# Shorter attention units, merges that begin with the gate chunk, and output transposes that wait for no word from VectorE

## The chip, the cores and the metric

The kernel runs on one core of one Trainium2 chip. Its engines are TensorE (PE, with PEld for the loads of its stationary operand), VectorE (DVE), ScalarE (ACT), GpSimd (POOL) and SyncE (SP), which issues the DMAs. The metric is the time of one execution on the device in microseconds; lower is better.

## The reference

Two layers of a hybrid backbone over 384 tokens of width 1024: one tile of 128 context tokens and two tiles of latent tokens. Every layer normalises its input, projects it, runs three token mixers (retention, differential attention, gated delta rule), merges them, projects the merged rows, and ends with an expert layer. The parts that the change touches:

```python
def attend(qblk):                                   # differential attention, per head
    s = jnp.einsum('bqhpd,bkhpd->bhpqk', qblk, k).astype(F32) * scale
    p = jax.nn.softmax(s, axis=-1)                  # two maps, p = 0 and 1
    wts = p[:, :, 0] - lam * p[:, :, 1]
    return jnp.einsum('bhqk,bkhe->bqhe', wts.astype(v.dtype), v)

merged = jnp.einsum('blnw,nwd->blnd', branches, lw['w_branch'])
gates = jax.nn.sigmoid(m_g.reshape(B, L, N_BRANCH, D_MODEL))   # m_g: columns of h @ w_in
m = jnp.sum(gates * merged, axis=2) @ lw['w_out']
```

Context tokens see 128 keys, latent tokens 384 (their own 256 and 128 from a cache). All values are float32.

## The kernel before

A layer is a row of stages, each a block in which every engine has its own program; all engines meet at a block's end. The loop over the two layers is a loop on the chip. Each mixer is followed by a merge, so there are three merges in a layer, and the output projection follows the third.

**How a matrix product is made.** `pe_project` multiplies in float32 quality with rounded operands: features and weights are split into a high and a low part, and three matmuls (high x high, low x high, high x low) are added in a PSUM bank. Weights come in chunks of 1024 x 512, issued by SP as four DMAs of 512 KB into one of two ring slots. ScalarE rounds a chunk tile by tile into `weights_high`, which holds four tiles (`act_high`, line 265), GpSimd subtracts (line 293), and TensorE follows: 8 weight tiles x 3 token tiles x 3 matmuls = 72 matmuls a chunk (lines 317 to 321). A semaphore counts the low parts, another the high tiles that are free again. After each chunk TensorE drains and frees the ring slot.

**A merge** (`stage_merge`) has four chunks: gate columns 0 to 511, branch columns 0 to 511, then both for columns 512 to 1023. TensorE runs them as a loop of two passes (gate and branch). The gate product needs the layer's features, which are there already; the branch product needs the mixer's output H, transposed. Before all else TensorE transposes H (24 blocks of 128 x 128, line 350) into banks 0 to 5, ScalarE copies each bank rounded (line 366), and VectorE writes the low part (line 372). TensorE waits for a word from VectorE (`ready`) before the transposes and for all six low parts before the first product. The products write banks 0 to 2 (gate) and 3 to 5 (branch). ScalarE takes the sigmoid of the gate banks (line 1726), VectorE multiplies and adds.

**The output projection** (`stage_out`) begins in the same way, with the merged rows; its first chunk has been loaded by the stage before.

**The attention** (`stage_diff`) has 24 units a layer: 8 narrow ones (128 keys) for the context tile, then 16 wide ones (384 keys). A unit u goes through the engines so:

- TensorE: two score products (line 1030), later the transposes of the weights (line 1041) and the product with V (line 1054), in the order scores(u+2), transposes(u), product(u-1).
- VectorE: two row maxima of the scores (line 975), times -scale (line 977); after the exponentials the reciprocals of the two row sums (line 990), the second times -lambda (line 991), the second map scaled (line 993), the weights as first map times its reciprocal plus that (line 996); then the maxima of unit u+2, and the copy of output u-1 (line 982).
- ScalarE: the two exponentials with row sums (line 928), a copy of the transposed weights (line 948), squares of the output for the norm that follows (line 652).

After every third unit, eight times, TensorE computes a piece of the layer's modulation rows (line 430) and VectorE adds its four partial sums (lines 441, 442).

Of the kernel before, what the change touches and what calls it, by code (L numbers as in the profile page):

```python
# [11 lines left out]
ALU = mybir.AluOpType  # L12
# [133 lines left out]
def build(nc, I, O, debug=None):  # L146
    ctx = ExitStack()
    with ctx:
# [118 lines left out]
        def act_split(act, s, base, chunks, use, more=False, loop=True):  # L267
# [75 lines left out]
        def pe_transpose_tokens(pe, src, ready, turned):  # L343

            for t in range(TILES):
                pe.wait_ge(ready, t + 1)
# [12 lines left out]
        def act_turned_high(act, dst, s, full=False):  # L359
            for n in range(2 * TILES):  # L360
# [5 lines left out]
                nc.scalar.activation(features_view(dst, n), PS[n].rearrange("p (k n) -> p k n", k=4), ACT.Copy)\  # L366
                    .then_inc(s["turned_high"], 1)

        def dve_turned_low(dve, high, low, s, banks=range(2 * TILES)):
            for n in banks:  # L370
                dve.wait_ge(s["turned_high"], n + 1)
                nc.vector.tensor_tensor(features_view(low, n), PS[n].rearrange("p (k n) -> p k n", k=4),
                                        features_view(high, n).bitcast(F32), ALU.subtract).then_inc(s["turned_low"], 1)
# [495 lines left out]
        def stage_diff(l):  # L869
# [16 lines left out]
            LSUM, NLAM = SM[:, 608:610], SM[:, 610:611]  # L886
            COLS = SM[:, 640:664]
# [7 lines left out]
            with nc.Block(no_gpsimd_drain=True) as block:  # L895
# [15 lines left out]
                def _(act):  # L911
                    for n in range(2 * D_HEADS):
# [6 lines left out]
                        nc.scalar.activation((KTT if isk else QT)[:, h, :], PS[n % 4][:, 0:w], ACT.Copy).then_inc(s["copied"], 1)  # L919

                    def exps(u):
                        t, h = units[u]
                        a, b = span(t)
                        act.wait_ge(s["maxes"], u + 1)
                        if u >= 2:
                            act.wait_ge(s["weights"], u - 1)
                        for p in range(2):
                            ins = nc.scalar.activation(PP[:, u % 2, p, 0:b - a], PS[4 + 2 * (u % 2) + p][:, 0:b - a],
                                                       ACT.Exp, bias=MX[:, u, p:p + 1], scale=scale,
                                                       accum_out=SS[:, u, p:p + 1])  # L930
# [25 lines left out]
                def _(dve):  # L956
# [13 lines left out]
                    def maxes(u):  # L970
# [15 lines left out]
                    for u in range(U):  # L986
# [3 lines left out]
                        c.link(nc.vector.reciprocal(SS[:, u, :], SS[:, u, :]))  # L990
                        c.link(nc.vector.tensor_tensor(SS[:, u, 1:2], SS[:, u, 1:2], NLAM, ALU.mult))
# [4 lines left out]
                        nc.vector.scalar_tensor_tensor(WW[:, u % 2, 0:b - a], pp[:, 0, 0:b - a], SS[:, u, 0:1],  # L996
                                                       pp[:, 1, 0:b - a], ALU.mult, ALU.add).then_inc(s["weights"], 1)
# [682 lines left out]
        def stage_merge(l, n_branch, ahead):  # L1680

            s = signals(STREAM + "gate_banks_free branch_banks_free done"
                        " turned turned_high turned_low ready gate used chain ahead small")
# [3 lines left out]
            chunks = D // CHUNK  # L1687
            col = COL_GATES + n_branch * D
            with nc.Block(no_gpsimd_drain=True) as block:
# [783 lines left out]
```

## Time and profile before

| what | us |
|---|---|
| median of 3 runs (4624.5 to 4637.73) | 4626.7 |
| the profiled execution | 4621.84 |
| its span, first to last instruction | 4620.0 |
| TensorE busy in the span | 3935.6 (85%) |
| VectorE busy | 2747.9 (59%) |
| ScalarE busy | 1552.8 (34%) |
| GpSimd busy | 1693.3 (37%) |

The shares are averages over stages with different limits, so what a change in one stage is worth is read in that stage. In a timeline a row has start and duration in us, the engine, the line of the kernel, what is written and read, and in brackets how long the engine was idle before and what ended that. Durations of neighbours overlap a little, since an instruction starts before the one ahead of it has written its last value; the distance from start to start is the cost. The granted clock of TensorE is a share of 2.4 GHz: 0.5 is 1.2 GHz, 1.0 is 2.4.

### The profile page before, as it was taken

To read this page: it belongs to the slowest core of one execution; us is meant where nothing else is said; L and a number is where in the kernel's file an instruction comes from. 1 tells how busy PE (TensorE), PEld (TensorE's weight loads), DVE (VectorE), ACT (ScalarE), POOL (GpSimd) and SP (SyncE) were. 2 spreads that over 40 slices of the span, in tenths; PEclk is the share of its full clock that TensorE was granted. 3 is DMA by queue.
4 is the path that set the end of the run, shared out by engine and by line. 5 is a ranking of instruction groups with operands and counts; after the bars stand their busy time and mean duration, and the time that the engine had idled before them with its cause. 6 is when DMAs were issued, how large, how long until landed. Compare 5 with 4: busy or idle time off the path is not lost. (4 is left out here: it accounts for less than half of the span.)

```text
span 4620.0 us, 62027 instructions
## 1 busy us (share of the span) xinstructions
PE 3935.6 (85%) x20616; PEld 3269.5 (71%) x20616; DVE 2747.9 (59%) x5936; ACT 1552.8 (34%) x3206; POOL 1693.3 (37%) x1392
## 2 busy tenths in 40 slices
PE   5788798787889979999867887987877899799998
PEld 3567487566688868888645665875666888688876
DVE  3212646564268976668932135565643688766698
ACT  2334433222331282224423344332223313722244
POOL 2245154333433303344432441533433333043453
PEclk7899798897989999999978998988888999999999
DMA  5333232001328829999753332310012388399997
GB/s 199 120 119 111 92 116 78 6 6 37 123 96 302 319 103 352 354 351 370 295 181 119 119 120 101 111 65 5 6 55 106 106 324 294 121 357 353 356 372 275
DMA packets 335078, 819.39 MB, mean 177 GB/s; under 512 B 29548, under 2 KB 109500, under 8 KB 332732
## 3 DMA queue, kind: packets, MB, share of 16 engines
q1 hardware_dynamic: 258772, 530.74, 32.5%
q0 software_dynamic: 73728, 268.47, 15.5%
q10 hardware_dynamic: 2304, 16.78, 0.9%
q8 instruction: 142, 2.33, 0.2%
q14 instruction: 132, 1.08, 0.1%
HBM read 791.15 MB, written 24.74 MB: 177 GB/s over the span
## 5 line engine op out<-in xcount | busy, mean ns | idle before, releaser
L293 POOL TENSOR_TENSOR weight_ring_low<-weight_ring,weights_high 128x512 fp32r<-128x512 f32 x608 | 800.6, 1321 | 1271.2 <-ACT weights_high L265 1270.6
L2065 PE MATMUL bank<-work,weight_ring 128*128 128x256 f32 x4096 | 905.1, 379 | 1.6 <-ACT gates_z L2165 1.6
L2065 PEld LDWEIGHTS bank<-work,weight_ring 128*128 128x128 f32 x4096 | 777.1, 190 | 111.3 <-issue 1.9
L265 ACT ACTIVATE weights_high<-weight_ring 128x512 fp32r<-128x512 f32 x608 | 378.7, 631 | 800.8 <-PE bank L318 547.7
L317 PE MATMUL bank<-weights_high,h_features_high 128*128 128x512 f32 x960 | 385.2, 401 | 52.0 <-POOL weight_ring_low L293 34.1
L2081 PE MATMUL bank<-expert_low,expert_gates_split 128*128 128x512 f32 x1024 | 401.2, 392 | 0.0
L318 PE MATMUL bank<-weights_high,h_features_low 128*128 128x512 f32 x960 | 380.7, 397 | 0.0
L321 PE MATMUL bank<-weight_ring_low,h_features_high 128*128 128x512 f32 x960 | 380.2, 396 | 0.0
L317 PEld LDWEIGHTS bank<-weights_high,h_features_high 128*128 128x128 f32 x960 | 184.7, 192 | 105.3 <-POOL weight_ring_low L293 60.4
L2337 DVE TENSOR_TENSOR expert_gates_split<-work,expert_gates_split 128x256 fp32r<-128x256 f32 x256 | 108.8, 425 | 244.9 <-ACT expert_gates_split L2151 240.5
L2143 ACT ACTIVATE expert_high<-weight_ring 128x1024 fp32r<-128x1024 f32 x128 | 134.5, 1052 | 352.9 <-DMA weight_ring<-in_peer_v_dram 343.9
L334 PE MATMUL bank<-h_features_high,weights_high 128*128 128x384 f32 x640 | 219.9, 344 | 20.3 <-POOL weight_ring_low L293 10.1
L2080 PE MATMUL bank<-expert_high,expert_gates_split 128*128 128x512 f32 x512 | 216.1, 422 | 19.8 <-DVE expert_low L2331 15.2
L2081 PEld LDWEIGHTS bank<-expert_low,expert_gates_split 128*128 128x128 f32 x1024 | 193.6, 189 | 36.1
L2080 PE MATMUL bank<-h_features_high,expert_gates_split 128*128 128x512 f32 x512 | 214.1, 418 | 5.3 <-DVE expert_gates_split L2337 5.3
L335 PE MATMUL bank<-h_features_low,weights_high 128*128 128x384 f32 x640 | 217.4, 340 | 0.0
L338 PE MATMUL bank<-h_features_high,weight_ring_low 128*128 128x384 f32 x640 | 217.3, 339 | 0.0
L321 PEld LDWEIGHTS bank<-weight_ring_low,h_features_high 128*128 128x128 f32 x960 | 184.3, 192 | 39.6
L318 PEld LDWEIGHTS bank<-weights_high,h_features_low 128*128 128x128 f32 x960 | 184.7, 192 | 37.7
L2143 ACT ACTIVATE h_features_high<-weight_ring 128x1024 fp32r<-128x1024 f32 x128 | 134.6, 1052 | 219.5 <-DMA weight_ring<-in_peer_v_dram 204.1
L2134 ACT ACTIVATE work<-bank 128x512 f32<-128x512 f32 x128 | 75.3, 588 | 389.7 <-PE bank L2065 389.7
L2082 PE MATMUL bank<-expert_high,expert_gates_split 128*128 128x512 f32 x512 | 201.5, 393 | 0.0
(405 smaller groups left out, 8267.7 us busy)
## 6 DMA issues: line engine op xcount, KB each, us to landing
weight_ring<-in_peer_u_columns_dram SPq DMA_DIRECT2D x256, 512.0 KB, 6.3
weight_ring<-in_peer_v_dram SPq DMA_DIRECT2D x256, 512.0 KB, 5.7
weight_ring<-in_w_in_dram SPq DMA_DIRECT2D x208, 512.0 KB, 5.3
weight_ring<-in_w_mod_dram SPq DMA_DIRECT2D x32, 1024.0 KB, 5.2
weight_ring<-in_w_branch_dram SPq DMA_DIRECT2D x48, 512.0 KB, 6.7
weight_ring<-in_w_mod_dram SPq DMA_DIRECT2D x32, 512.0 KB, 6.1
weight_ring<-in_peer_wq_dram SPq DMA_DIRECT2D x32, 512.0 KB, 5.8
merged<-gate_matrix_rest SPq DMA_DIRECT2D x32, 512.0 KB, 8.4
```

Source lines behind the costliest of these rows:

```text
L265: nc.scalar.activation(WH[:, k % HIGHS, :], RW[:, j, k, :], ACT.Copy).then_inc(s["high"], 1)
L293: ops.tensor_tensor(RWL[:, j, k, :], RW[:, j, k, :], WH[:, k % HIGHS, :].bitcast(F32), ALU.subtract)\
L317: nc.tensor.matmul(PS[3 * j + t], xh[:, k, rows], WH[:, k % HIGHS, :], start=(k == 0), stop=False)
L318: mm = nc.tensor.matmul(PS[3 * j + t], xl[:, k, rows], WH[:, k % HIGHS, :], start=False, stop=False)
L321: mm = nc.tensor.matmul(PS[3 * j + t], xh[:, k, rows], RWL[:, j, k, :], start=False, stop=(k == KT - 1))
L334: nc.tensor.matmul(out, WH[:, k % HIGHS, cols], HTH[:, k, :], start=(k == 0), stop=False)
L335: mm = nc.tensor.matmul(out, WH[:, k % HIGHS, cols], HTL[:, k, :], start=False, stop=False)
L338: mm = nc.tensor.matmul(out, RWL[:, j, k, cols], HTH[:, k, :], start=False, stop=(k == KT - 1))
L2065: mm = nc.tensor.matmul(PS[4 + p % 2][:, b * DENSE:(b + 1) * DENSE], UR[:, q % RB, k * P:(k + 1) * P], HTF[:, k, :], start=(k == 0), stop= ...
L2080: nc.tensor.matmul(out, wh, hi[:, cs], start=(n == 0), stop=False)
L2081: nc.tensor.matmul(out, wh, lo[:, cs], start=False, stop=False)
L2143: nc.scalar.activation(VHI[n % 4], UR[:, q % RB, :], ACT.Copy).then_inc(s["v_high"], 1)
```

## The change

In the attention the second map is not scaled any more. The weights are the second map times (-lambda x first sum / second sum) plus the first map, and the copy of the output multiplies by the first map's reciprocal. Q is scaled by -scale when it is copied to its transposed place, so that the scores come negated: the row minimum is at once the bias of the exponential, and each of the two exponentials waits for its own minimum. On VectorE a wide unit before:

```order
L990 RECIPROCAL small<-small 128x2 [waits stage1_18]
L991 TENSOR_TENSOR small<-small 128x1 [waits stage1_8]
L993 TENSOR_SCALAR weight_ring<-weight_ring,small 128x384 [waits stage1_8]
L996 SCALAR_TENSOR_TENSOR weight_ring<-weight_ring,small 128x384 [waits stage1_20,stage1_8]
L975 TENSOR_REDUCE small<-bank 128x1 [waits stage1_16]
L975 TENSOR_REDUCE small<-bank 128x1
L977 TENSOR_SCALAR small<-small 128x2 [waits stage1_8]
L982 COPY h_tokens<-bank 128x128 [waits stage1_22]
```

and the same unit now:

```order
L994 RECIPROCAL small<-small 128x2 [waits stage1_18]
L995 SCALAR_TENSOR_TENSOR small<-small 128x1 [waits stage1_8]
L1000 SCALAR_TENSOR_TENSOR weight_ring<-weight_ring,small 128x384 [waits stage1_20,stage1_8]
L979 TENSOR_REDUCE small<-bank 128x1 [waits stage1_16]
L979 TENSOR_REDUCE small<-bank 128x1
L985 TENSOR_SCALAR h_tokens<-bank,small 128x128 [waits stage1_22]
```

Two instructions are gone, one over the 384 columns and one over two columns, and the copy has a factor.

In a merge five of the six banks are transposed first, into banks 3 to 7, and the gate product no longer waits for them. The sixth is transposed into bank 6 between the first gate product and the first branch product. The loop over two passes is written out on TensorE. How TensorE opens a merge (the first of a layer) before:

```order
L350 MATMUL bank0<-triangles,h_tokens 128x128 [waits stage2_18]
L350 MATMUL bank0<-triangles,h_tokens 128x128 x3
L350 MATMUL bank1<-triangles,h_tokens 128x128 x4
...
L350 MATMUL bank5<-triangles,h_tokens 128x128 x4
L308 UNCONDITIONAL_BRANCH [waits stage2_17]
L308 ISA
L313 ISA [waits stage2_12]
L317 MATMUL bank0<-weights_high_51,h_features_high 128x512 [waits stage2_3]
```

and now, up to the begin of the branch product:

```order
L1718 MATMUL bank3<-triangles,h_tokens 128x128 x4
...
L1718 MATMUL bank7<-triangles,h_tokens 128x128 x4
L1730 MATMUL bank0<-weights_high_51,h_features_high 128x512 [waits stage2_3,stage2_12]
...
L1734 MATMUL bank2<-weight_ring_low_50,h_features_high 128x512
L1718 MATMUL bank6<-triangles,h_tokens 128x128 [waits stage2_17]
L1718 MATMUL bank6<-triangles,h_tokens 128x128 x3
L1730 MATMUL bank3<-weights_high_51,branch_features_high_52 128x512 [waits stage2_3,stage2_17,stage2_13]
```

The waits for VectorE's word (stage2_18) and for the low parts (stage2_17) have left the opening; the second stands now at the sixth bank and at the branch product. On ScalarE the opening of that merge before:

```order
L366 ACTIVATE branch_features_high<-bank 128x4x128 [waits stage2_15] x6
L265 ACTIVATE weights_high<-weight_ring 128x512 [waits stage2_2,stage2_4]
...
L265 ACTIVATE weights_high<-weight_ring 128x512 [waits stage2_2]
L1726 ACT_TABLE_LOAD [waits stage2_14]
L1726 ACTIVATE work<-bank 128x512 [waits stage2_20]
```

and now:

```order
L265 ACTIVATE weights_high<-weight_ring 128x512 [waits stage2_2,stage2_4]
L265 ACTIVATE weights_high<-weight_ring 128x512 [waits stage2_2]
L265 ACTIVATE weights_high<-weight_ring 128x512 [waits stage2_2,stage2_5]
L265 ACTIVATE weights_high<-weight_ring 128x512 [waits stage2_2]
L368 ACTIVATE branch_features_high<-bank 128x4x128 [waits stage2_15] x5
L265 ACTIVATE weights_high<-weight_ring 128x512 [waits stage2_2,stage2_6]
...
L368 ACTIVATE branch_features_high<-bank 128x4x128 [waits stage2_15]
L1764 ACT_TABLE_LOAD [waits stage2_14]
L1764 ACTIVATE work<-bank 128x512 [waits stage2_19]
```

Four weight tiles are rounded before the first five copies; the sixth copy stands ahead of the first sigmoid. In merge and output projection TensorE no longer waits for `ready`. The diff, cut:

```diff
         def act_split(act, s, base, chunks, use, more=False, loop=True, begun=lambda: None):
...
             if base == 0:
                 act_high(act, s, 0, 0, 0, range(HIGHS))
+            begun()
...
@@ stage_diff
+            RR = SM[:, 664:712].rearrange("p (u a) -> p u a", a=2)
...
-                        nc.scalar.activation((KTT if isk else QT)[:, h, :], PS[n % 4][:, 0:w], ACT.Copy).then_inc(s["copied"], 1)
+                        nc.scalar.activation((KTT if isk else QT)[:, h, :], PS[n % 4][:, 0:w], ACT.Copy,
+                                             scale=1.0 if isk else -scale).then_inc(s["copied"], 1)
...
-                            c.mark(nc.vector.tensor_reduce(MX[:, u, p:p + 1], PS[4 + 2 * (u % 2) + p][:, 0:b - a], AX, ALU.max))
-                        c.sync()
-                        nc.vector.tensor_scalar(MX[:, u, :], MX[:, u, :], -scale, None, ALU.mult).then_inc(s["maxes"], 1)
+                            nc.vector.tensor_reduce(MX[:, u, p:p + 1], PS[4 + 2 * (u % 2) + p][:, 0:b - a], AX, ALU.min)\
+                                .then_inc(s["maxes"], 1)
...
-                        nc.vector.tensor_copy(H[:, t, h * P:(h + 1) * P], PS[2][:, 0:P]).then_inc(s["ocopy"], 1)
+                        nc.vector.tensor_scalar(H[:, t, h * P:(h + 1) * P], PS[2][:, 0:P], RR[:, u, 0:1], None, ALU.mult)\
+                            .then_inc(s["ocopy"], 1)
...
-                        c.link(nc.vector.tensor_scalar(pp[:, 1, 0:b - a], pp[:, 1, 0:b - a], SS[:, u, 1:2], None, ALU.mult))
...
@@ stage_merge, TensorE
-                    pe_transpose_tokens(pe, H, s["ready"], s["turned"])
-                    pe.wait_ge(s["turned_low"], 2 * TILES)
-                    pe_project(pe, s, ((HTH, HTL), (OTH, OTL)), 2 * chunks, 0,
-                               lambda i, j: (s["branch_banks_free" if j else "gate_banks_free"], i + 1), s["done"])
...
+                    for n in range(late):
+                        turn(n)
+                    for i in range(chunks):
+                        product(i, 0, HTH, HTL)
+                        if i == 0:
+                            pe.wait_ge(s["turned_low"], 4)
+                            turn(late)
+                        product(i, 1, OTH, OTL)
...
@@ stage_merge, ScalarE
-                    act_turned_high(act, OTH, s)
...
+                        if i == 0:
+                            act_turned_high(act, OTH, s, tiles=(late,), banks=turn_banks)
...
+                    act_split(act, s, 0, 2 * chunks, use,
+                              begun=lambda: act_turned_high(act, OTH, s, tiles=range(late), banks=turn_banks))
...
@@ stage_out, TensorE
-                    pe_transpose_tokens(pe, MACC, s["ready"], s["turned"])
+                    pe_transpose_tokens(pe, MACC, None, s["turned"])
```

`turn(n)` transposes four blocks into bank (3, 4, 5, 6, 7, 6)[n], `late` is 5, and `product` is the body of `pe_project` for one chunk, with a wait for the fifth and the sixth low part before the first branch product's first and fifth weight tile.

## Rows read from the trace of the kernel before

**Rows 1.** The page's first line.

```profile
span 4620.0 us, 62027 instructions
```

**Rows 2.** Busy time by engine over the wide units; column order: PE, PEld, DVE, ACT, POOL.

```profile
476.00:541.00 65.00, 46.50 (x308) 27.94 (x306) 53.37 (x159) 33.36 (x123) 0.00 (x0) 0.87 0.22 72
```

**Rows 3.** Timeline of VectorE, one plain wide unit: start, duration, line, tiles, [idle before].

```profile
506.37 0.15 DVE L990 RECIPROCAL small<-small 128x2 f32<-128x2 f32 x1
...
506.76 0.42 DVE L993 TENSOR_SCALAR weight_ring<-weight_ring,small 128x384 f32<-128x384 f32 x1
507.21 0.62 DVE L996 SCALAR_TENSOR_TENSOR weight_ring<-weight_ring,small 128x384 f32<-128x384 f32 x1
507.75 1.02 DVE L975 TENSOR_REDUCE small<-bank 128x1 f32<-128x384 f32 x2
...
509.14 0.29 DVE L982 COPY h_tokens<-bank 128x128 f32<-128x128 f32 x1 [0.17 <-PE bank L1054]
509.35 0.15 DVE L990 RECIPROCAL small<-small 128x2 f32<-128x2 f32 x1
```

**Rows 4.** Timeline, the second merge opens: TensorE, weights' issue, ScalarE, first matmul.

```profile
549.27 5.37 PE L350 MATMUL bank<-triangles,h_tokens 128*128 128x128 f32 x24 [9.78 <-DVEq L224]
549.32 2.06 SPq L235 DMA_DIRECT2D weight_ring<-in_w_in_dram  x4
...
555.16 2.17 ACT L265 ACTIVATE weights_high<-weight_ring 128x512 fp32r<-128x512 f32 x4
...
557.18 0.50 PE L317 MATMUL bank<-weights_high,h_features_high 128*128 128x512 f32 x1 [2.55 <-POOL weight_ring_low L293]
```

**Rows 5.** DMA issues, first quarter in that merge; the last column is us to landing.

```profile
weight_ring<-in_w_in_dram SPq DMA_DIRECT2D x1, 512.0 KB, 3.8
```

**Rows 6.** Timeline, a wide unit at the slow clock: transposes on TensorE, copy on VectorE.

```profile
488.42 0.90 PE L1041 MATMUL bank<-triangles,weight_ring 128*128 128x128 f32 x3 [0.24 <-DVE weight_ring L996]
...
490.47 0.29 DVE L982 COPY h_tokens<-bank 128x128 f32<-128x128 f32 x1 [0.96 <-PE bank L1054]
```

**Rows 7.** Timeline of VectorE, a wide unit with a modulation piece.

```profile
503.26 1.01 DVE L975 TENSOR_REDUCE small<-bank 128x1 f32<-128x384 f32 x2
...
504.38 1.30 DVE L441 TENSOR_TENSOR gdn_states<-gdn_states,bank 2x256 f32<-2x256 f32 x3
```

**Rows 8.** Timeline of VectorE, a narrow unit: scaling, weights, copy.

```profile
468.23 0.28 DVE L993 TENSOR_SCALAR weight_ring<-weight_ring,small 128x128 f32<-128x128 f32 x1
468.55 0.35 DVE L996 SCALAR_TENSOR_TENSOR weight_ring<-weight_ring,small 128x128 f32<-128x128 f32 x1
...
469.89 0.29 DVE L982 COPY h_tokens<-bank 128x128 f32<-128x128 f32 x1 [0.39 <-PE bank L1054]
```

**Rows 9.** Timeline, the fifth merge opens: weights' issue, first rounded weight tiles.

```profile
2848.99 2.05 SPq L235 DMA_DIRECT2D weight_ring<-in_w_in_dram  x4
...
2853.93 2.20 ACT L265 ACTIVATE weights_high<-weight_ring 128x512 fp32r<-128x512 f32 x4
```

**Rows 10.** Timeline of TensorE in that second merge: between products, at the loop's edge.

```profile
574.81 0.39 PE L318 MATMUL bank<-weights_high,h_features_low 128*128 128x512 f32 x1
575.04 0.39 PE L321 MATMUL bank<-weight_ring_low,h_features_high 128*128 128x512 f32 x1
575.67 0.49 PE L317 MATMUL bank<-weights_high,branch_features_high 128*128 128x512 f32 x1 [0.24 <-issue]
...
591.89 0.39 PE L321 MATMUL bank<-weight_ring_low,branch_features_high 128*128 128x512 f32 x1
593.14 0.39 PE L317 MATMUL bank<-weights_high,h_features_high 128*128 128x512 f32 x1 [0.86 <-issue]
```

**Rows 11.** Timeline of TensorE, two matmuls at the slow clock, same merge.

```profile
558.48 0.63 PE L321 MATMUL bank<-weight_ring_low,h_features_high 128*128 128x512 f32 x1
558.90 0.63 PE L317 MATMUL bank<-weights_high,h_features_high 128*128 128x512 f32 x1
```

**Rows 12.** VectorE's clearing of semaphores as the output projection begins: duration min/median/max in ns.

```profile
L224 DVEq EVENT_SEMAPHORE_RANGE_CLEAR  x1: 402/402/402, 1213.2 to 1213.2; - x1
```

More of the change, by code:

```diff
@@ L265, in act_high, with act_split @@
                 nc.scalar.activation(WH[:, k % HIGHS, :], RW[:, j, k, :], ACT.Copy).then_inc(s["high"], 1)
-        def act_split(act, s, base, chunks, use, more=False, loop=True):
+        def act_split(act, s, base, chunks, use, more=False, loop=True, begun=lambda: None):
             def pair(i, last):
@@ L345, in pe_transpose_tokens @@
             for t in range(TILES):
-                pe.wait_ge(ready, t + 1)
+                if ready is not None:
+                    pe.wait_ge(ready, t + 1)
                 for b in range(2):
@@ L357, in build, with act_turned_high @@
         HTF = BIG[:, 0:KT * DEC_SEQ].rearrange("p (k n) -> p k n", k=KT)
-        def act_turned_high(act, dst, s, full=False):
-            for n in range(2 * TILES):
+        def act_turned_high(act, dst, s, full=False, tiles=range(2 * TILES), banks=range(2 * TILES)):
+            for n in tiles:
                 act.wait_ge(s["turned"], n + 1)
@@ L365, in act_turned_high, with dve_turned_low @@
                                          ACT.Copy)
-                nc.scalar.activation(features_view(dst, n), PS[n].rearrange("p (k n) -> p k n", k=4), ACT.Copy)\
+                nc.scalar.activation(features_view(dst, n), PS[banks[n]].rearrange("p (k n) -> p k n", k=4), ACT.Copy)\
                     .then_inc(s["turned_high"], 1)
-        def dve_turned_low(dve, high, low, s, banks=range(2 * TILES)):
-            for n in banks:
+        def dve_turned_low(dve, high, low, s, tiles=range(2 * TILES), banks=range(2 * TILES)):
+            for n in tiles:
                 dve.wait_ge(s["turned_high"], n + 1)
-                nc.vector.tensor_tensor(features_view(low, n), PS[n].rearrange("p (k n) -> p k n", k=4),
+                nc.vector.tensor_tensor(features_view(low, n), PS[banks[n]].rearrange("p (k n) -> p k n", k=4),
                                         features_view(high, n).bitcast(F32), ALU.subtract).then_inc(s["turned_low"], 1)
@@ L923, in exps @@
                         a, b = span(t)
-                        act.wait_ge(s["maxes"], u + 1)
                         if u >= 2:
@@ L1682, in stage_merge @@
             s = signals(STREAM + "gate_banks_free branch_banks_free done"
-                        " turned turned_high turned_low ready gate used chain ahead small")
+                        " turned turned_high turned_low gate used chain ahead small")
             GT = BIG[:, 0:TILES * CHUNK].rearrange("p (t n) -> p t n", t=TILES)
@@ L1687, in stage_merge @@
             chunks = D // CHUNK
+            turn_banks = (3, 4, 5, 6, 7, 6)
+            late = 2 * TILES - 1
             col = COL_GATES + n_branch * D
@@ L1705, in _, with turn, product @@
                     pe_start(pe, s)
-                    pe_transpose_tokens(pe, H, s["ready"], s["turned"])
-                    pe.wait_ge(s["turned_low"], 2 * TILES)
-                    pe_project(pe, s, ((HTH, HTL), (OTH, OTL)), 2 * chunks, 0,
-                               lambda i, j: (s["branch_banks_free" if j else "gate_banks_free"], i + 1), s["done"])
+                    def turn(n):
+                        t, b = divmod(n, 2)
+                        for k in range(4):
+                            kk = 4 * b + k
+                            mm = nc.tensor.transpose(PS[turn_banks[n]][:, k * P:(k + 1) * P], H[:, t, kk * P:(kk + 1) * P], ID)
+                        mm.then_inc(s["turned"], 1)
+                    def product(i, j, xh, xl):
+                        pe.wait_ge(s["branch_banks_free" if j else "gate_banks_free"], i + 1)
+                        for k in range(KT):
+                            if j and i == 0 and k in (0, 4):
+                                pe.wait_ge(s["turned_low"], late + k // 4)
+                            pe.wait_ge(s["low"], KT * (2 * i + j) + k + 1)
+                            for t in range(TILES):
+                                rows, out = slice(t * P, (t + 1) * P), PS[3 * j + t]
+                                nc.tensor.matmul(out, xh[:, k, rows], WH[:, k % HIGHS, :], start=(k == 0), stop=False)
+                                mm = nc.tensor.matmul(out, xl[:, k, rows], WH[:, k % HIGHS, :], start=False, stop=False)
+                                if t == TILES - 1:
+                                    mm.then_inc(s["high_free"], 1)
+                                mm = nc.tensor.matmul(out, xh[:, k, rows], RWL[:, j, k, :], start=False, stop=(k == KT - 1))
+                                if k == KT - 1:
+                                    mm.then_inc(s["done"], 1)
+                        pe.drain().then_inc(s["free"], 1)
+                    for n in range(late):
[6 more added lines that the diff above has]
+                        product(i, 1, OTH, OTL)
                 @block.gpsimd
```

19 lines of the change are left out of this document (9 added, 10 removed).

## The prediction

> **What bounds the kernel now.** I read the page first: one core, a span of 4620.0 us [rows 1]. It is the sum of stages that run one after the other, with all engines meeting at the end of each, so a gain counts where it shortens the chain of one stage. The change touches three kinds of stage in each of two layers: one differential attention, three merges, one output projection. I looked at each by its timeline.
>
> In the attention, the reader should follow VectorE from one unit (one head of one token tile) to the next. During the 16 wide units of a layer (384 keys) VectorE is busy 53.37 of 65.00 us and TensorE 46.50, at a mean granted clock of 0.87 [rows 2]. A plain wide unit lasts 2.98 us, from reciprocal to reciprocal (506.37 to 509.35), with no idle but 0.17 us before the output copy, which waits for TensorE's product with V [rows 3]. So the loop is: reciprocal, lambda product, scaling of the second map, weights, then TensorE's transposes and product, then the copy. The two row maxima and their negation run beside TensorE's part.
>
> In a merge, TensorE transposes H for 5.37 us, ScalarE copies six banks, and only then rounds the first four weight tiles (555.16); the first matmul follows at 557.18, 2.02 us later [rows 4]. The weights were issued at 549.32, and the first quarter lands 3.8 us after its issue [rows 4, 5]. So the first weights lie there from 553.12 while ScalarE still copies transposes.
>
> **Attention, plain wide units.** The change removes the scaling of the second map. Its slot, from its start to that of the weights, is 507.21 - 506.76 = 0.45 us, and it stands on the loop [rows 3]. The negation goes too, but the copy waits for TensorE after it, so it is worth nothing here. After the edit the unit is 2.98 - 0.45 = 2.53 us. What is late next is the same TensorE part: 509.14 - 507.75 = 1.39 us from weights to copy. The copy becomes a multiplication by a column and the small product one with two factors; the trace has neither in this form. The nearest rows are the copy itself and the scaling of 384 columns, 0.29 and 0.42 us [rows 3]. I take no change; the upper end is 0.13 us more in each unit, 6 us over 48 units, the lower end zero because the same columns still come from the same bank. ScalarE's exponentials can start after the first of two minima instead of after both and the negation; ScalarE isn't the one waited for, so I count nothing.
>
> A layer has 8 plain wide units whose copy is late by TensorE's chain in this way: 8 x 0.45 = 3.6 us. Two more run while TensorE is slow: there its transposes waited only 0.24 us for the weights and the copy waited 0.96 us for TensorE [rows 6]. There TensorE is the bound, and 2 x 0.24 = 0.5 us is all that can come.
>
> **Units with a modulation piece.** After every third unit VectorE adds four partial sums and nothing waits for TensorE, so both removals count: the scaling's 0.45, and of the 1.12 us from the first reduction to the first sum (503.26 to 504.38) what is over the pair's own slot. The pair takes 1.01 us, so 0.11 us is left, or up to 0.2 with the overlap that neighbours show [rows 7]. I take 0.6 together; 5 such wide units give 3.0 us a layer.
>
> **The 8 narrow units (128 keys).** The scaling's slot is 468.55 - 468.23 = 0.32 us, and the copy waits 0.39 us for TensorE, so the chain is the same [rows 8]. Six of the 8 gain it: 1.9 us. The two with a modulation piece wait for TensorE's pieces and gain nothing.
>
> Attention together: (3.6 + 0.5 + 3.0 + 1.9) x 2 layers = 18.0 us.
>
> **Merges, the opening.** ScalarE now rounds four weight tiles before it touches the transposes, so the first matmul comes after the landing plus the same 2.02 us. In the merge of rows 4 that is 555.16 - 553.12 = 2.0 us earlier. In the fifth merge the clock rose sooner, ScalarE was ready at 2853.93, and the landing is 2848.99 + 3.8 = 2852.79: 1.1 us [rows 4, 9]. The six give 2.1, 2.0, 1.3, 2.1, 1.1 and 1.6, 10.2 us in all; I take 9.8 for the step from landing to ScalarE. Twenty transposes at 5.37 / 24 = 0.22 us end about 4.5 us after their start, ahead of the first matmul. Behind the moved copies stands weight tile 5: four roundings (2.17 us [rows 4]) and five copies of the same width put it some 4.9 us after the landing, and TensorE wants it 2.02 + 36 x 0.23 = 10.3 us after [rows 4, 10]. So it is covered, by 4 us less one rounding and one GpSimd pass.
>
> **The sixth bank.** Four transposes now stand between the first and the second product. At the slow clock they cost 4 x 0.22 = 0.9 us; between products the clock is full, where a matmul's pitch falls from 0.42 to 0.23 us [rows 10, 11], so 0.5. I take 0.55, six times: 3.3 us lost. The two copies behind them have four weight tiles (36 x 0.23 = 8.3 us) before TensorE asks. The sigmoids come some microsecond later; that too ends before the fifth tile of the second product.
>
> **The loop.** TensorE's loop over two chunks is written out. From the last matmul of one product to the first of the next it is 575.67 - 575.04 = 0.63 us with the drain alone and 593.14 - 591.89 = 1.25 us across the loop's edge [rows 10]. I take the difference, 0.62 us, six times: 3.7 us. Written out, 144 matmuls more stand in the program of each merge; the trace has no wait of TensorE for code that I could name, so the cost is bounded by zero and by the edge's own 0.62 us. The Trainium skill (Advanced Engine Details and Errata, Control Flow Timing) puts a taken branch at about 51 ns and a compare-and-branch at 108 ns; by that page the edge would be worth an estimated 0.16 us a merge and this term 1 us, but the rows show four times that, and the measurement decides.
>
> Merges together: 9.8 - 3.3 + 3.7 = 10.2 us.
>
> **Output projection.** TensorE's transposes wait for VectorE's clearing of semaphores, which takes 0.40 us at 1213.2 [rows 12]; here the transposes lead the chain, so 0.4 us in each of two layers: 0.8 us. Elsewhere the vanished wait is hidden by the landing.
>
> **Sum.** 18.0 + 10.2 + 0.8 = 29.0 us. The profiled execution took 4621.84 us, 5 us under the median of 4626.7, 0.1%. Against the median: 4626.7 - 29.0 = 4597.7, so 4598 us.
>
> **Rivals.** About 0.3% (14 us, so 4613) is what a measurement of this kernel can tell from no change.
>
> *TensorE's slow clock takes over the attention.* For it: at the mean clock of 0.87 some units are already bound by TensorE [rows 2, 6]. Then each of 10 plain wide units gains 0.24 and those with a modulation piece nothing: (2.4 + 1.9) x 2 = 8.6 instead of 18.0, total 19.6, 4607 us. Against it: the same work in less time makes TensorE busier, not idler.
>
> *The openings give nothing*, because the clock comes back later by what the earlier start brings. Total 18.8, 4608 us. With both rivals 9.4, 4617 us, which is no change.
>
> *More than I count*: the attention's slow units lose the 0.96 us for which VectorE waits there [rows 6] (two a layer, 4 us in all, and a similar sum in the narrow ones), and the seven half-clock matmuls at each opening (0.42 instead of 0.23 us [rows 10, 11]) vanish. Some 16 us more, 4582.
>
> *Slower: the clock stays low after a shorter lead.* Each merge now leads with 20 transposes instead of 24, then a pause for the weights. If the pause held TensorE at 1.2 GHz through the whole first product, 65 more matmuls would cost 0.2 us each, 13 us a merge, 78 in all: 4598 + 78 = 4676. It decides the sign from 24 more slow matmuls in each merge (29.0 / 6 / 0.2). Against it: after the present pause the clock falls for seven matmuls and is back, and the pause gets shorter (553.5 to 555.2 instead of 554.6 to 557.2). The Trainium skill (TensorE: Matmul & The Clock Gate, Part 1) says that throttled is the default and activity releases it; by that rule the trace agrees on the fall after the pause, and the rule leaves open whether the shorter lead still raises the clock.
>
> **Chances.** Forecast 0.58 (own range 4588 to 4608); slow attention 0.15; empty openings 0.08; both 0.07; more 0.08; slower 0.04. Faster by over 0.3%: 0.58, 0.13 of the second, 0.07 of the third and the 0.08, so 0.86. Within: 0.02 + 0.01 + 0.07 = 0.10. Slower: 0.04. The range from 4582 to 4614 leaves out most of the double rival, the slow one and half of the fast one.
>
> **What would show it.** Plain wide units of 2.5 us from reciprocal to reciprocal, with the copy still waiting for TensorE; units with a modulation piece shorter by 0.6; the first matmul of a merge 5.9 us after the weights' issue; four transposes and a step of about 1.2 us between first and second product; 0.63 us where the loop's edge was. Wrong would be: waits of VectorE for TensorE of 0.9 us in most units, more than a dozen half-clock matmuls at an opening, or new idle time of TensorE amid the written-out products.

## The result and the profile after

The changed kernel took 4598.88 us (median of 4 runs, 4591.94 to 4602.63) against 4627.83 us before, a ratio of 0.9937 with a 95% interval from 0.9924 to 0.9949: 0.6% faster, 29 us. The profiled execution took 4598.2 us. The page begins:

```profile
span 4596.4 us, 61719 instructions
```

The span is 23.6 us shorter than that of [rows 1]. By stages, on the timeline of each layer (attention and delta rule from the first instruction to the last one ahead of the norm that ends them, a merge from its weights' issue to its last sum, the output projection from its first DMA to its last sum):

| stage | before, us | after, us | difference |
|---|---|---|---|
| attention | 99.4, 98.6 | 87.7, 87.9 | -22.4 |
| six merges, sum | 482.5 | 468.1 | -14.4 |
| output projection | 45.4, 45.5 | 45.9, 45.7 | +0.7 |
| delta rule (not edited) | 287.0, 287.6 | 292.2, 295.6 | +13.2 |

So the edited stages gave 36 us, 7 more than I had summed, and in this pair of executions a stage that the change doesn't touch took 13 back.

VectorE in a plain wide unit after the change, columns as in [rows 3]:

```profile
487.37 0.15 DVE L994 RECIPROCAL small<-small 128x2 f32<-128x2 f32 x1
487.56 0.22 DVE L995 SCALAR_TENSOR_TENSOR small<-small 128x1 f32<-128x1 f32 x1
487.81 0.62 DVE L1000 SCALAR_TENSOR_TENSOR weight_ring<-weight_ring,small 128x384 f32<-128x384 f32 x1
488.35 1.02 DVE L979 TENSOR_REDUCE small<-bank 128x1 f32<-128x384 f32 x2
489.74 0.35 DVE L985 TENSOR_SCALAR h_tokens<-bank,small 128x128 f32<-128x128 f32 x1 [0.38 <-PE bank L1058]
490.01 0.16 DVE L994 RECIPROCAL small<-small 128x2 f32<-128x2 f32 x1
```

It lasts 490.01 - 487.37 = 2.64 us, before 2.98 [rows 3]. Scaling and negation are gone; the copy still waits for TensorE, now 0.38 us. The small product's slot is 487.81 - 487.56 = 0.25 us and the copy's 490.01 - 489.74 = 0.27; before they were 0.20 and 0.21. In a unit with a modulation piece, where [rows 7] had 1.12 us from the first reduction to the first sum:

```profile
484.39 1.02 DVE L979 TENSOR_REDUCE small<-bank 128x1 f32<-128x384 f32 x2
485.32 1.29 DVE L443 TENSOR_TENSOR gdn_states<-gdn_states,bank 2x256 f32<-2x256 f32 x3
```

Now it is 0.93. The second merge opens so, to be laid beside [rows 4]:

```profile
534.37 3.96 PE L1718 MATMUL bank<-triangles,h_tokens 128*128 128x128 f32 x20 [9.81 <-PEq L898]
534.42 2.06 SPq L235 DMA_DIRECT2D weight_ring<-in_w_in_dram  x4
...
538.22 1.15 ACT L265 ACTIVATE weights_high<-weight_ring 128x512 fp32r<-128x512 f32 x2 [11.30 <-DMA weight_ring<-in_w_in_dram]
...
540.34 0.47 PE L1730 MATMUL bank<-weights_high,h_features_high 128*128 128x512 f32 x1 [2.02 <-POOL weight_ring_low L294]
```

ScalarE's first rounding waits for the DMA itself, 3.80 us after the issue, and the first matmul comes at 540.34, 5.92 us after it; before it was 7.86. Between the first two products, and where the loop's edge was, against [rows 10]:

```profile
558.15 0.39 PE L1734 MATMUL bank<-weight_ring_low,h_features_high 128*128 128x512 f32 x1
558.65 0.65 PE L1718 MATMUL bank<-triangles,h_tokens 128*128 128x128 f32 x4
559.06 0.48 PE L1730 MATMUL bank<-weights_high,branch_features_high 128*128 128x512 f32 x1
...
575.27 0.39 PE L1734 MATMUL bank<-weight_ring_low,branch_features_high 128*128 128x512 f32 x1
575.91 0.47 PE L1730 MATMUL bank<-weights_high,h_features_high 128*128 128x512 f32 x1 [0.26 <-issue]
```

The step with four transposes is 559.06 - 558.15 = 0.91 us instead of 0.63, so they cost 0.28; the former edge is 0.64 instead of 1.25. In the third merge of a layer something more happened. Its first matmuls:

```profile
1125.61 0.47 PE L1730 MATMUL bank<-weights_high,h_features_high 128*128 128x512 f32 x1 [1.36 <-POOL weight_ring_low L294]
1125.91 0.40 PE L1731 MATMUL bank<-weights_high,h_features_low 128*128 128x512 f32 x1
1126.15 0.40 PE L1734 MATMUL bank<-weight_ring_low,h_features_high 128*128 128x512 f32 x1
```

They start 0.30 and 0.24 us after each other: none is at the slow clock, where before each opening had seven or eight steps of 0.35 us or more, most of them at the pitch of [rows 11]. Behind the openings no step inside a product is longer than 0.33 us, so weight tile 5 and the late sixth copy were covered, as forecast.

### The profile page after: what moved, and what is told of

The parts are those of the page before. It is cut to its first block and busy times, and to the rows that moved or that the text cites. A ratio compares the mean times of both kernels' runs of the same rounds, so it can differ in the third digit from the quotient of the medians.

```text
span 4596.4 us, 61719 instructions
## 1 busy us (share of the span) xinstructions
PE 3932.0 (86%) x20616; PEld 3268.9 (71%) x20616; DVE 2728.6 (59%) x5840; ACT 1550.2 (34%) x3206; POOL 1695.7 (37%) x1392
## 5 line engine op out<-in xcount | busy, mean ns | idle before, releaser
L318 PE MATMUL bank<-weights_high,h_features_high 128*128 128x512 f32 x672 | 267.7, 398 | 31.9 <-POOL weight_ring_low L294 18.6
L319 PE MATMUL bank<-weights_high,h_features_low 128*128 128x512 f32 x672 | 264.3, 393 | 0.0
L322 PE MATMUL bank<-weight_ring_low,h_features_high 128*128 128x512 f32 x672 | 264.3, 393 | 0.0
L335 PE MATMUL bank<-h_features_high,weights_high 128*128 128x384 f32 x640 | 220.2, 344 | 20.2 <-POOL weight_ring_low L294 10.2
L2117 PE MATMUL bank<-h_features_high,expert_gates_split 128*128 128x512 f32 x512 | 214.1, 418 | 4.7 <-DVE expert_gates_split L2374 4.7
L2119 PE MATMUL bank<-h_features_high,expert_gates_split 128*128 128x512 f32 x512 | 200.0, 391 | 0.0
L1194 DVE SCALAR_TENSOR_TENSOR work<-bank,work 128x125 f32<-128x125 f32 (+2 forms) x576 | 188.0, 409 | 0.0
L318 PEld LDWEIGHTS bank<-weights_high,h_features_high 128*128 128x128 f32 x672 | 128.1, 191 | 69.4 <-POOL weight_ring_low L294 35.0
```

What stands on the lines that cost most here:

```text
L318: nc.tensor.matmul(PS[3 * j + t], xh[:, k, rows], WH[:, k % HIGHS, :], start=(k == 0), stop=False)
L319: mm = nc.tensor.matmul(PS[3 * j + t], xl[:, k, rows], WH[:, k % HIGHS, :], start=False, stop=False)
L322: mm = nc.tensor.matmul(PS[3 * j + t], xh[:, k, rows], RWL[:, j, k, :], start=False, stop=(k == KT - 1))
L335: nc.tensor.matmul(out, WH[:, k % HIGHS, cols], HTH[:, k, :], start=(k == 0), stop=False)
L2117: nc.tensor.matmul(out, wh, hi[:, cs], start=(n == 0), stop=False)
L2119: mm = nc.tensor.matmul(out, wl, hi[:, cs], start=False, stop=(n == N_KEYS - 1))
```

## The experiments

**Where the 13 us of the delta rule come from.** For that stage's whole stretch in both layers of the changed kernel, each row has start and end, length, the busy time and count of each engine as in [rows 2], the mean granted clock, and the share and rate of the DMA:

```profile
821.38:1113.57 292.19, 239.35 (x2000) 194.31 (x2000) 171.62 (x408) 60.47 (x137) 108.28 (x132) 0.83 0.02 5
3108.61:3404.24 295.63, 241.12 (x2000) 195.95 (x2000) 171.52 (x408) 60.47 (x137) 108.35 (x132) 0.83 0.02 5
```

TensorE works the same 2000 matmuls, at a mean granted clock of 0.83; in the first profile of before it was 0.86 and 0.85 in 287.0 and 287.6 us. Two theories: the clock falls there now and then, whatever the kernel; or the change lengthens the stage. The kernel before was profiled once more, unaltered.

> The kernel before once more, unaltered, for a second profile of its delta-rule stages. Theory (their duration follows from where TensorE's clock happens to fall): other than 287.0 and 287.6 us by 2 us or more in at least one layer. Rival (fixed by the program): 287 to 288 us in both.

```profile
839.48:1134.92 295.44, 241.14 (x2000) 195.35 (x2000) 171.84 (x408) 60.49 (x137) 108.18 (x132) 0.83 0.02 5
3153.10:3439.99 286.89, 231.62 (x2000) 188.08 (x2000) 171.04 (x408) 60.38 (x137) 108.51 (x132) 0.86 0.02 5
```

The same program has both durations in one execution: 295.4 us at 0.83 in the first layer, 286.9 us at 0.86 in the second. These two layers also show where the 8.5 us lie. One stretch of the stage, with the same 139 matmuls, in the first and in the second layer:

```profile
899.98:922.08 22.10, 19.82 (x139) 14.84 (x137) 8.78 (x26) 4.07 (x8) 11.13 (x15) 0.61 0.09 24
3212.00:3227.70 15.70, 12.83 (x139) 9.58 (x137) 8.18 (x25) 4.06 (x8) 11.29 (x15) 1.00 0.12 34
```

It took 22.10 us at a mean granted clock of 0.61, so for the most part at 1.2 GHz, and 15.70 us at 2.4 GHz throughout: 6.4 us. Another 2.3 us go the same way some 25 us later; the smaller differences of either sign also lie in stretches that are partly at 1.2 GHz. Where both layers are at the full clock they keep step within 0.2 us. The same 139 matmuls took 20.94 us at 0.67 in the changed kernel's second layer. Profiled again, the changed kernel had 288.9 and 288.0.

> The changed kernel once more, unaltered, for a second profile of its delta-rule stages and for its ratio beside the two parts. Theory: at least one of the two delta-rule stages has another duration than the 292.2 and 295.6 us of the first profile, by 3 us or more, while the attention (87.6, 87.9) and the first matmul of each merge (5.9 us after the weights' issue) repeat within 0.3 us; ratio 0.993 to 0.995. Rival (the change itself lengthens that stage): 292 and 296 again within 1 us.

The delta rule did as the theory said. The first matmul of a merge came 5.9 to 6.2 us after the issue; the attention, with 87.6 and 88.6 us, repeated in the first layer and was 0.7 off in the second, more than the 0.3 I had allowed. The time was 4591.61 us, ratio 0.992 (0.9903 to 0.9937), a little below my range. Then the delta-rule stage alone was moved in time:

```diff
+        def stage_wait(l):
...
+                    nc.vector.tensor_copy(SPARE.rearrange("p (a n) -> p a n", a=8), TRI)
...
+            stage_wait(l)
             stage_gdn(l)
```

> Kernel before with a stage of about 2 us (one copy of 1024 columns on VectorE) put ahead of each delta-rule stage, which is itself unaltered, as is all that it reads. Theory (that stage's duration follows from where TensorE's clock happens to fall and rise in it): its duration changes from 287.0 and 287.6 us by 3 us or more in at least one layer, with other stretches at the slow clock. Rival (its duration is fixed by what the change left behind): 287 to 288 us in both layers, as before.

Measured 287.0 and 295.4 us (one run, 4637.26). It fits, but since before_again shows the same spread with no delay, it proves nothing of the delay. Over all 14 profiles (with after_third below) the stage took 286 to 289 us in 16 of 28 cases and 292 to 296 in 12. With the old loop in the merges 4 of 12 cases were long, with the loop written out 8 of 16; so few cases don't tell whether the change makes the long one more frequent.

**The parts alone.** Kernel before with `stage_diff` of the changed kernel:

> Kernel before with the attention part of the change alone. Theory (the three parts add up, and the 13 us by which the two delta-rule stages were longer after the change come from TensorE's clock, which fell there once more in that execution): the attention stages are 11 us shorter each (99.4 to 87.6 and 98.6 to 87.9 as after the change), the time 20 to 23 us under that of before, a ratio of about 0.995, and the delta-rule stages may lie anywhere from 287 to 296 us. Rival (the change itself lengthens the delta-rule stage, from what the attention leaves behind): both delta-rule stages at 292 us or more, and the time only some 9 us shorter, 0.998.

Measured 4605.93 us, 26 us under before, ratio 0.9946 (0.9931 to 0.996); attention 88.3 and 87.9 us, delta rule 287.9 and 287.9. The attention alone gives the greater part, and the rival falls. Kernel before with `stage_merge` and its helpers of the changed kernel:

> Kernel before with the merge part alone (gate product first, sixth bank late, loop written out). Theory: the six merges are 1 to 3 us shorter each, 14 us in all as after the change, of which my prediction had 10.2; ratio 0.997 to 0.998. Rival (the longer program of TensorE lengthens the delta-rule stages that follow): both of these at 292 us or more, and the time hardly changed, within 4 us of before.

Measured 4623.55 us, ratio 0.9982 (0.9972 to 0.9992). The six merges sum to 467.9 us, 14.6 less than before. The time is 8 us under before (by the interval 4 to 13), less than the 14 expected; the delta rule took 293.3 and 293.9 in the profile. That agrees with the rival's durations, but its reason fell with before_again, which has the old program and 295.4. The two ratios multiply to 0.9928; the whole change in the same job had 0.992. So the parts add up within these intervals. Next TensorE's loop alone, written out in the merges:

```diff
-            with pe.Fori(0, chunks // 2) as i:
+            def one(i):
...
+            if written:
+                for i in range(chunks // 2):
+                    one(i)
+            else:
+                with pe.Fori(0, chunks // 2) as i:
+                    one(i)
```

> Kernel before with one edit: TensorE's loop over the two passes of a merge is written out; transposes and waits stay. Theory (the loop's edge costs its own time): the step from the second to the third product falls from 1.09 to 1.26 us to 0.65, six times, 3 us in all; the time 3 us shorter, not to be told from before. Rival (the longer program makes TensorE wait for its code): new idle time of TensorE between matmuls in the second pass, and no gain in the merges. The delta-rule stages that follow lie anywhere from 287 to 296 us by the theory of the clock, at 292 or more by the theory that the longer program slows them.

Measured 4627.94 us, ratio 0.9993 (0.9971 to 1.0014), not to be told from before, as expected. The timeline of TensorE at the former edge:

```profile
590.08 0.39 PE L321 MATMUL bank<-weight_ring_low,branch_features_high 128*128 128x512 f32 x1
590.73 0.47 PE L317 MATMUL bank<-weights_high,h_features_high 128*128 128x512 f32 x1 [0.26 <-issue]
```

0.65 us, in all six merges; no new idle time stands between the matmuls of the second pass. The merges sum to 480.5 us, 2.0 under the first profile of before and 3.2 under the second.

**What a unit is made of.** One part of the attention's edit, the negated scores:

```diff
-                            c.mark(nc.vector.tensor_reduce(MX[:, u, p:p + 1], ..., AX, ALU.max))
-                        c.sync()
-                        nc.vector.tensor_scalar(MX[:, u, :], MX[:, u, :], -scale, None, ALU.mult).then_inc(s["maxes"], 1)
+                            nc.vector.tensor_reduce(MX[:, u, p:p + 1], ..., AX, ALU.min).then_inc(s["maxes"], 1)
```

> Kernel before with one part of the attention's edit: Q scaled by minus scale, row minima as biases, no negation on VectorE; scaling of the second map and plain copy stay. My prediction's term: plain wide units stay at 2.98 us, since the copy waits for TensorE anyway; its wait grows from 0.17 to about 0.25 us; units with a modulation piece fall from 4.49 by 0.1 to 0.2; the attention is 1 to 2 us shorter a layer. Rival (the earlier exponentials shorten the loop): plain units of 2.8 us or less.

```profile
496.10 0.15 DVE L990 RECIPROCAL small<-small 128x2 f32<-128x2 f32 x1
...
496.48 0.42 DVE L993 TENSOR_SCALAR weight_ring<-weight_ring,small 128x384 f32<-128x384 f32 x1
496.94 0.62 DVE L996 SCALAR_TENSOR_TENSOR weight_ring<-weight_ring,small 128x384 f32<-128x384 f32 x1
497.47 1.01 DVE L976 TENSOR_REDUCE small<-bank 128x1 f32<-128x384 f32 x2
498.87 0.29 DVE L982 COPY h_tokens<-bank 128x128 f32<-128x128 f32 x1 [0.38 <-PE bank L1054]
499.08 0.15 DVE L990 RECIPROCAL small<-small 128x2 f32<-128x2 f32 x1
```

The unit stays at 2.98 us: what the negation leaves free is all waited away ahead of the copy, 0.38 us instead of 0.17 (I had expected 0.25). Units with a modulation piece fall from 4.49 to 4.29, by 0.20. The attention took 95.2 and 98.5 us, 4.2 and 0.1 less than before, where I had expected 1 to 2. That is the clock: in the first layer the two units of 3.7 to 3.8 us that stood at the slow clock before did not occur, in the second five plain units took 3.3 to 3.9 us, at mean granted clocks of 0.53 to 0.84. Next the changed kernel without the factor in the copy:

```diff
-                        nc.vector.tensor_scalar(H[...], PS[2][:, 0:P], RR[:, u, 0:1], None, ALU.mult)
+                        nc.vector.tensor_copy(H[...], PS[2][:, 0:P])
```

> The changed kernel with the output copied without its factor (so the first map's row sum is not divided out of the output). In the changed kernel a plain wide unit lasts 2.64 us where I had predicted 2.53; the copy's slot grew from 0.21 to 0.27 and that of the small product from 0.20 to 0.25. Theory (these two slots stand on the loop): units of 2.58 us, units with a modulation piece of 3.90, the attention 1.0 to 1.5 us shorter a layer than after the change. Rival (the rest of TensorE's chain makes the difference): 2.64 as before this edit.

```profile
487.40 0.15 DVE L993 RECIPROCAL small<-small 128x2 f32<-128x2 f32 x1
487.59 0.22 DVE L994 SCALAR_TENSOR_TENSOR small<-small 128x1 f32<-128x1 f32 x1
487.84 0.62 DVE L999 SCALAR_TENSOR_TENSOR weight_ring<-weight_ring,small 128x384 f32<-128x384 f32 x1
488.38 1.02 DVE L979 TENSOR_REDUCE small<-bank 128x1 f32<-128x384 f32 x2
489.77 0.29 DVE L985 COPY h_tokens<-bank 128x128 f32<-128x128 f32 x1 [0.38 <-PE bank L1057]
489.98 0.15 DVE L993 RECIPROCAL small<-small 128x2 f32<-128x2 f32 x1
```

2.58 us, and 3.90 with a modulation piece: the factor costs 0.06 us in each unit, on the loop. The other 0.05 us is put down to the small product, whose slot is 0.25 us here as well; it had no run of its own. The attention took 86.4 and 85.5 us, 1.3 and 2.4 less than after the change; in the second layer no plain unit was slow.

**The word from VectorE.** Kernel before with the output projection's wait taken out (the transposes read what the stage before has finished):

```diff
-                    pe_transpose_tokens(pe, MACC, s["ready"], s["turned"])
+                    pe_transpose_tokens(pe, MACC, None, s["turned"])
```

> Kernel before with the output projection's part alone: its transposes don't wait for VectorE's word. My prediction: the transposes start 0.4 us sooner after the stage's first DMA issue (0.49 us before), the first product too, 0.8 us in two layers. Rival (seen after the change, 0.35 us): TensorE is itself at work on its start for most of that time, so 0.1 us is gained, and the clock in the first matmuls moves the stage by more than that, up or down by 0.5 us.

Timeline of the first layer: DMA issue and first transpose of the kernel before, then DMA issue, first transpose and first matmul of this one.

```profile
1213.20 0.82 SPq L1767 DMA_DIRECT2D work<-mod_rows  x2
...
1213.69 0.48 PE L350 MATMUL bank<-triangles,merged 128*128 128x128 f32 x1 [5.63 <-DVEq L224]
```

```profile
1222.03 0.82 SPq L1768 DMA_DIRECT2D work<-mod_rows  x2
...
1222.38 0.45 PE L351 MATMUL bank<-triangles,merged 128*128 128x128 f32 x1 [5.49 <-PEq L1690]
...
1229.64 0.77 PE L317 MATMUL bank<-weights_high,branch_features_high 128*128 128x512 f32 x1 [2.71 <-POOL weight_ring_low L293]
```

The transposes start 0.35 us after the stage's first DMA instead of 0.49, and idle time ahead of them now ends by TensorE's own sequencer. The gain is 0.14 us; the first matmul comes 7.61 and 7.64 us after the issue, before 7.74 and 7.82, and 7.99 and 7.78 in the second profile. The clock moves it by more, as the rival had it: in the first profile of the changed kernel the transposes also start 0.34 us after the issue, but take 5.09 and 4.84 us where before they took 4.51 and 4.64, and the stage was longer for it (45.9 and 45.7 us). The run itself took 4638.7 us against 4621.26, one execution each; both of its delta-rule stages were long, 294.7 and 293.7 us.

**A further step.** If a unit is the loop through weights, transposes, product, copy, reciprocal and small product, the last two can leave it: they fit into the wait ahead of the copy. `factors` holds the two.

```diff
                         if u + 2 < U:
                             maxes(u + 2)
...
+                        if u + 1 < U:
+                            factors(u + 1)
                         if u >= 1:
                             ocopy(u - 1)
```

> The changed kernel, with the reciprocal and the small product of unit u+1 moved ahead of the output copy of unit u-1 on VectorE. In the changed kernel a plain wide unit lasts 2.64 us, and VectorE waits 0.38 us for TensorE ahead of the copy. Theory (a plain unit is now the loop from weights through TensorE's transposes and product to the copy, 1.39 us, and back through copy, reciprocal, small product): the two moved instructions, 0.19 and 0.25 us, fit into the wait, a plain wide unit falls to 2.2 us, units with a modulation piece stay at 3.96, the narrow ones gain 0.2 to 0.4; 10 to 13 us in both layers, ratio to before 0.991. Rival (TensorE's own work bounds the unit, 2.07 us at the full clock but 3.6 at the slow one): units of 2.5 to 2.6 in most places and under 4 us gained in all.

Timeline of a plain wide unit, VectorE and TensorE's first transposes:

```profile
496.00 0.16 DVE L990 RECIPROCAL small<-small 128x2 f32<-128x2 f32 x1
...
496.19 0.22 DVE L991 SCALAR_TENSOR_TENSOR small<-small 128x1 f32<-128x1 f32 x1
...
496.46 0.35 DVE L985 TENSOR_SCALAR h_tokens<-bank,small 128x128 f32<-128x128 f32 x1
...
496.73 0.61 DVE L1004 SCALAR_TENSOR_TENSOR weight_ring<-weight_ring,small 128x384 f32<-128x384 f32 x1
...
497.32 1.02 DVE L979 TENSOR_REDUCE small<-bank 128x1 f32<-128x384 f32 x2
497.39 0.31 PEld L1051 LDWEIGHTS bank<-triangles,weight_ring 128*128 128x128 f32 x3 [0.74 <-DVE weight_ring L1004]
...
498.26 0.16 DVE L990 RECIPROCAL small<-small 128x2 f32<-128x2 f32 x1
```

498.26 - 496.00 = 2.26 us, others 2.16; the copy no longer waits, so VectorE is now the bound. The attention took 81.7 and 83.6 us, and the time was 4586.37 us, ratio 0.9903 (0.9887 to 0.9919). The units with a modulation piece stay at 3.93, and of the narrow ones three fell by 0.5 to 0.9 us and three became longer (4.44 to 4.90, 4.37 to 4.61 and 1.90 to 2.55). It was run again beside the changed kernel:

> The kernel with the reciprocal and the small product moved ahead of the output copy, unaltered, beside the changed kernel in the same job. Its first profile has plain wide units of 2.16 and 2.26 us and attention stages of 81.7 and 83.6 us, where the changed kernel has 87.6 to 88.5. Theory (what the attention stage saves arrives in the time): 10 to 11 us under the changed kernel, a ratio to before lower by 0.0023. Rival (it is given back in the stages that follow, since the medians of the first job were only 5 us apart): within 5 us of the changed kernel again.

> The changed kernel, unaltered, as the partner of the kernel with the factors first. Both theories: ratio to before of 0.992 to 0.994; attention stages of 87.5 to 88.5 us; delta-rule stages anywhere from 287 to 296 us.

Measured 4590.93 us, 0.9916 (0.9904 to 0.9929), and 4596.64 us, 0.9933 (0.9918 to 0.9947). In both jobs it is 5 to 6 us under the changed kernel, where the attention stages say 11; the intervals overlap. It beats the kernel before clearly, and the changed one in both medians. The profiles say more if the two delta-rule stages are taken off their spans: 4002.8 and 4001.5 us remain here, 4008.6, 4013.2 and 4010.2 for the changed kernel. So 6 to 12 us arrive in the rest of the program.

## Why the prediction was right

The forecast was 4598 us and the time 4598.88. That they lie within 1 us of each other is luck. In the profiled pair the edited stages gave 36 us and not 29, since attention and merges were too small in the sum, and the delta rule, which was not in it, took 13 back. In the other two jobs the same kernel was 40 and 33 us under before, and without the delta rule the profiled spans were 4045.5 and 4051.7 us before and 4008.6 to 4013.2 after. What held is the mechanism of each term; the sizes came out so:

- **Attention, 18.0 predicted, 22 measured.** The mechanism held: scaling off the loop, negation worth nothing in plain units, the copy still late by TensorE. The term of the plain unit was mis-sized: 0.45 predicted, 0.34 measured, since I took the new forms of copy and small product at no cost. They cost 0.06 (plain_copy) and, by its slot, 0.05; the upper end that I gave, 0.13, was nearer than the zero that I took. The units with a modulation piece gave 0.53 instead of 0.6: the negation was worth 0.20 there (neg_only), and the same 0.11 came off. The narrow units gave 2.4 us a layer instead of 1.9; two of them ran at the full clock now. In the first layer these three kinds give 7.4 us, where I had 8.5. What made up for it is mostly the clock, and that was luck: of the two slow units a layer one is left at 3.5 to 3.6 us (in some profiles two at 2.8 to 3.4), and the last unit, which I had counted as a plain one though it took 3.94 us at a mean granted clock of 0.61, fell to 2.64 at the full clock. That is 2.5 us a layer instead of 0.5, a part of the rival *more than I count*. The rest, 1.8 and 0.7 us in the two layers, lies ahead of the first reciprocal and behind the last; I had not counted it.
- **Opening, 9.8 predicted, 9.6 measured**: 2.0, 1.9, 1.3, 1.9, 1.0 and 1.4 us earlier. The landing sets the first matmul, as said; it comes 2.14 us behind it in all six, where I had 2.02 and 0.07 for the step from landing to ScalarE.
- **Sixth bank, 3.3 predicted as a loss, 1.7 measured** (0.28 each). I had added four pitches to the old step of 0.63. The first transpose stands 0.49 us behind the last matmul, and the branch product 0.41 behind that: a part of the drain's step is now filled by the transposes.
- **Loop's edge, 3.7 predicted, 3.1 measured.** The step across the edge took 1.09 to 1.25 us and takes 0.65 now, so the edge cost 0.44 to 0.60; I had taken the dearest. By the Trainium skill (Advanced Engine Details and Errata, Control Flow Timing), which gives about 51 ns for a branch-always and 108 ns for a compare-and-branch, the term would have been an estimated 1 us; the runs measured three times that.
- **Merges in sum 10.2 predicted, 14.4 measured.** The terms above give 11. Nearly all that is missing, 1.6 us in each of two merges, is the other part of the rival *more than I count*, the vanished slow matmuls, for a third of the merges: the third merge of each layer had none in 12 of the 14 cases that the profiles with the new merges hold, the first two of each layer in 1 of 28. Why it is the third stays open; no run was made for it.
- **Output projection, 0.8 predicted, 0.3 measured at its begin (out_only), and no gain of the whole stage.** VectorE's clearing of 0.40 us ran beside TensorE's own start, of which only 0.14 was left to win. I had taken the duration of the releaser for the length of the wait.
- **The slower rival** did not come: in the seven profiles with the new merges no opening has more than eight slow steps, where 24 more than before would have been needed. With the old merges four openings, in att_only, delay_gdn and out_only, had 14.
- **A slip in the rivals.** The sum without the openings is 29.0 - 9.8 = 19.2 us, not 18.8, and 9.8 instead of 9.4 with both rivals; no chance hangs on 0.4 us.

## What to carry over

An operation on a loop is worth its slot there, and the form that replaces it has a price on the same loop, even if it is one operand more: ask for each new form which slot it stands in. A wait is worth the time from its end back to when the waiting engine was itself ready, not the length of what it waited for. And before a stage that nobody edited is explained, the old program should be profiled twice.

## What the runs showed of the hardware

The delta-rule stage takes 286 to 289 or 292 to 296 us in one and the same program, at a mean granted clock of TensorE of 0.85 to 0.86 or 0.82 to 0.84; one stretch with the same 139 matmuls took 15.70 us at 1.00 and 22.10 at 0.61. VectorE's copy of 128 columns out of PSUM took 0.29 us, and 0.35 with a column as factor. The step between two of TensorE's products took 0.44 to 0.60 us more across the loop's edge than with the drain alone.
